# Where the cached keys of the sample attention are multiplied: in the prompt attention's stage or in the mLSTM's stage

## The diff under test

The eight key steps go from the prompt attention into the merged stage, each as one piece, two ahead of the mLSTM's first head and six among its heads. The turning and masking of the sample's queries go to the head of the merged stage, the sample softmax behind the third head's start, and the value steps later. Four buffers serve keys and values, instead of three and four; only the first two key tiles are loaded in the prompt attention. The prompt attention gets two PSUM buffers for scores and for outputs (before, one a kind of unit and one), its scores of unit i + 2 go between transposes and values of unit i, and three small tiles get a place of their own.

```diff
@@ -665,14 +665,7 @@
     xrow = sb(mid, "xrow", [MH, 6, P])
...
     kv0, kv1 = sb(kvs, "kv0", [P, AH * NKEY]), sb(kvs, "kv1", [P, AH * NKEY])
-    sqk = sb(kvs, "sqk", [P, 6, P])
-    qmask = sb(kvs, "qmask", [P, 3, NB, P])
-    psA = pb(kvs, "psA", [P, 2, 512])
     s_kv = [sem(kvs, f"s_kv{i}") for i in range(4)]
-    s_used = sem(kvs, "s_kv_used")
-    s_t, s_te, s_qm = (sem(kvs, n) for n in ("s_trans", "s_trans_out", "s_qmask"))
-    kv2 = sb(ap, "kv2", [P, AH * NKEY])
-    KEYS = (kv0, kv1, kv2)
     zat = za[:, :, :].rearrange("p t (c n) -> p c t n", c=3)
@@ -682,12 +675,10 @@
     WIDE = (P, 2 * P)
...
     pT = xT[:, :, :].rearrange("p k n -> p (k n)")[:, 0:6 * SEQ].rearrange("p (a n) -> p a n", a=2)
-    xspare = xT[:, :, :].rearrange("p k n -> p (k n)")[:, 6 * SEQ:6 * SEQ + 24]
-    nmx, lsum, rl = (xspare[:, 8 * i:8 * i + 8] for i in range(3))
+    nmx, lsum, rl = sb(ap, "nmx", [P, 8]), sb(ap, "lsum", [P, 8]), sb(ap, "rl", [P, 8])
     psTR = pb(ap, "psTR", [P, 2, 512])
-    psS = (pb(ap, "psS0", [P, 512]), pb(ap, "psS1", [P, 1024]))
-    psO = pb(ap, "psO", [P, 512])
-    SEGS = ((0, 0, 0, 1, 0), (1, 0, 1, 4, 1), (0, P, 5, 2, 2))
+    psS = pb(ap, "psS", [P, 2, 1024])
+    psO = pb(ap, "psO", [P, 2, 512])
 
@@ -701,41 +692,12 @@
         @block.sync
...
             sp.dma_start(cb[:, :], cb_in).then_inc(s_cb, 16)
-            for b in range(NB):
-                if b == 2:
-                    sp.wait_ge(s_cb, 16)
-                if b >= 3:
-                    sp.wait_ge(s_used, b - 2)
-                sp.dma_start(KEYS[b % 3][:, :], KT_cache[b].rearrange("d h k -> d (h k)")).then_inc(s_kv[b % 3], 16)
-            for b in range(2):
-                sp.wait_ge(s_used, 7 + b)
-                sp.dma_start(KEYS[b][:, :], VK[b].rearrange("k t n -> k (t n)")).then_inc(s_kv[b], 16)
+            for i, kv in enumerate((kv0, kv1)):
+                sp.dma_start(kv[:, :], KT_cache[i].rearrange("d h k -> d (h k)")).then_inc(s_kv[i], 16)
 
...
         def _(pe):
-            def sample_turned(n):
-                for i in range(3):
-                    last = pe.transpose(psA[:, 1, i * P:(i + 1) * P], zaw[:, 3 * n + i, :], ident)
-                last.then_inc(s_t, 1)
-
-            def key_part(b, seg):
-                if seg == 1:
-                    pe.wait_ge(s_kv[b % 3], 16 * (b // 3 + 1))
-                bank, at, t0, nt, g = SEGS[seg]
-                pe.wait_ge(s_qm, 2 + g)
-                keys = KEYS[b % 3][:, :].rearrange("p (h k) -> p h k", h=AH)
-                for j in range(AH):
-                    last = pe.matmul(psA[32 * j:32 * j + 32, bank, at:at + nt * P], qmask[:, g, b, 32 * j:32 * j + 32],
-                                     keys[:, j, t0 * P:(t0 + nt) * P], start=(b == 0 and bank == 1), stop=(b == NB - 1),
-                                     skip_group_check=True)
-                if seg == 2:
-                    last.then_inc(s_used, 1)
-
-            sample_turned(0)
             for hd in range(12):
-                if hd == 2:
-                    pe.wait_ge(s_te, 1)
-                    sample_turned(1)
                 if hd >= 2:
@@ -750,11 +712,11 @@
                 if i >= 2:
...
                 for g in range(3):
-                    last = pe.matmul(psS[jt][:, g * WIDE[jt]:(g + 1) * WIDE[jt]], head_of(0, 4 * g + hs)[:, jt, :],
+                    last = pe.matmul(psS[:, i % 2, g * WIDE[jt]:(g + 1) * WIDE[jt]], head_of(0, 4 * g + hs)[:, jt, :],
                                      head_of(1, 4 * g + hs)[:, 0:jt + 1, :], start=True, stop=True)
...
 
-            def turned_weights(i):
+            def values(i):
                 hs, jt = UNITS[i]
@@ -764,35 +726,21 @@
                         a = g * WIDE[jt] + s * P
...
                 last.then_inc(s_pt, 1)
-
-            def values(i):
-                hs, jt = UNITS[i]
+                if i + 2 < len(UNITS):
+                    scores(i + 2)
                 pe.wait_ge(s_pe, i + 1)
-                if i >= 1:
-                    pe.wait_ge(s_oe, i)
+                if i >= 2:
+                    pe.wait_ge(s_oe, i - 1)
                 for g in range(3):
...
                         a = g * WIDE[jt] + s * P
-                        last = pe.matmul(psO[:, 0:P], za[:, s, 2 * AW + (4 * g + hs) * AD:2 * AW + (4 * g + hs + 1) * AD],
+                        last = pe.matmul(psO[:, i % 2, 0:P], za[:, s, 2 * AW + (4 * g + hs) * AD:2 * AW + (4 * g + hs + 1) * AD],
                                          pT[:, i % 2, a:a + P], start=(g == 0 and s == 0), stop=(g == 2 and s == jt))
...
             for i in range(len(UNITS)):
-                if i + 2 < len(UNITS):
-                    scores(i + 2)
-                if i >= 1:
-                    key_part(i - 1, 1)
-                if i == 7:
-                    key_part(7, 1)
-                turned_weights(i)
-                if i >= 1:
-                    key_part(i - 1, 0)
-                    key_part(i - 1, 2)
-                if i == 7:
-                    key_part(7, 0)
-                    key_part(7, 2)
                 values(i)
@@ -828,31 +776,17 @@
 
...
         def _(dve):
-            def sample_out(n):
-                dve.wait_ge(s_t, n + 1)
-                dve.tensor_copy(sqk[:, 3 * n:3 * n + 3, :].rearrange("p a b -> p (a b)"), psA[:, 1, 0:3 * P]).then_inc(s_te, 1)
-
-            def queries(g):
-                dve.wait_ge(s_te, 1)
-                dve.tensor_tensor(qmask[:, g, :, :], sqk[:, g, :].unsqueeze(1).to_broadcast([P, NB, P]),
-                                  CBc("bcol").rearrange("p (b f) -> p b f", b=NB), ALU.mult).then_inc(s_qm, 1)
-
-            sample_out(0)
             dve.wait_ge(s_stored, stored_prompt)
...
                 dve.tensor_copy(turned_of(hd), psTR[:, hd % 2, :].rearrange("p (c t n) -> p c t n", c=2, t=2)).then_inc(s_qe, 1)
-                if hd == 3:
-                    sample_out(1)
-                if hd == 5:
-                    dve.memset(psA[:, 0, 0:3 * P], 0.0).then_inc(s_qm, 1)
             dve.wait_ge(s_cb, 16)
...
                 dve.wait_ge(s_ov, i + 1)
-                dve.tensor_copy(hBT[:, hs, jt * P:(jt + 1) * P], psO[:, 0:P]).then_inc(s_oe, 1)
+                dve.tensor_copy(hBT[:, hs, jt * P:(jt + 1) * P], psO[:, i % 2, 0:P]).then_inc(s_oe, 1)
 
@@ -862,19 +796,15 @@
                 if i >= 2:
...
                 n, at = 3 * WIDE[jt], (0, 3 * P)[jt]
-                dve.scalar_tensor_tensor(out=sS[:, i % 2, 0:n], in0=psS[jt][:, 0:n], scalar=SCALE,
+                dve.scalar_tensor_tensor(out=sS[:, i % 2, 0:n], in0=psS[:, i % 2, 0:n], scalar=SCALE,
                                          in1=CBc("amask")[:, at:at + n],
...
 
-            queries(0)
             masked(0)
             masked(1)
-            queries(1)
             for i in range(len(UNITS)):
-                if i == 1:
-                    queries(2)
                 dve.wait_ge(s_ex, i + 1)
@@ -893,6 +823,8 @@
 
...
     xct = sb(ap, "xct", [P, 3 * 2 * MD])
+    sqk = sb(ap, "sqk", [P, 6, P])
+    qmask = sb(ap, "qmask", [P, 3, NB, P])
     ssS = sb(ap, "ssS", [P, SKEY])
@@ -934,10 +866,9 @@
             j -= heads
...
 
-    psA2 = pb(ap, "psA2", [P, 512])
-    psA3 = (psA[:, 0, :], psA[:, 1, :], psA2[:, :])
-    psV = psA[:, :, :].rearrange("p a (b e) -> p (a b) e", e=AD)
-    psN = psA2[:, 3 * P:4 * P]
+    psA = pb(ap, "psA", [P, 3, 512])
+    psV = psA[:, 0:2, :].rearrange("p a (b e) -> p (a b) e", e=AD)
+    psN = psA[:, 2, 3 * P:4 * P]
     psTR = pb(ap, "mTR", [P, 512])
...
@@ -962,6 +894,7 @@
     s_cq = sem(ap, "s_cq")
...
 
+    SEGS = ((0, 0, 0, 1, 0), (1, 0, 1, 4, 1), (0, P, 5, 2, 2))
     PC_ = lambda q, t, hd: colsb[:, 8 * q + 4 * t + hd:8 * q + 4 * t + hd + 1]
@@ -979,26 +912,22 @@
                     sp.dma_start(place, CT[i, :, j:j + heads].rearrange("p h k v -> p (h k v)")).then_inc(s_ct[i % 4], 16)
...
 
-            def value_tile(b):
-                if b >= 4:
-                    sp.wait_ge(s_used, NB + b - 3)
-                sp.dma_start(KV[b % 4], VK[b].rearrange("k t n -> k (t n)")).then_inc(s_kv[b % 4], 16)
-
             sp.wait_ge(s_stored, n_stored[0])
-            value_tile(2)
-            value_tile(3)
-            state_tile(0)
-            value_tile(4)
-            value_tile(5)
-            state_tile(1)
-            sp.wait_ge(s_nm, 1)
-            state_tile(2)
-            sp.wait_ge(s_new, 1)
-            sp.wait_ge(s_rowd, 1)
-            sp.dma_start(nrow, n_rows).then_inc(s_ld, 16)
-            sp.dma_start(ntok, n_tok).then_inc(s_ld, 16)
-            value_tile(6)
-            value_tile(7)
+            for i in range(2, 2 * NB):
+                if i >= 4:
+                    sp.wait_ge(s_used, i - 3)
+                src = KT_cache[i].rearrange("d h k -> d (h k)") if i < NB else VK[i - NB].rearrange("k t n -> k (t n)")
+                sp.dma_start(KV[i % 4], src).then_inc(s_kv[i % 4], 16)
+                if i == 9:
+                    state_tile(0)
```

(116 more changed lines are left out.)

## What the kernel has to compute

```python
# sample attention, for each of 3 groups; 4 heads of 128, b = 8 sequences
kf = jnp.concatenate([kbuf, k], axis=1)
vf = jnp.concatenate([vbuf, v], axis=1)
kg, vg = kf[:, idx], vf[:, idx]           # window // dilation + 1 keys
s = jnp.einsum('bthe,btjhe->bthj', q, kg) * (E ** -0.5)
p, l, lse = masked_softmax_stats(s, valid)
o = jnp.einsum('bthj,btjhe->bthe', p, vg) / l[..., None]
# prompt attention: the same over 256 tokens with a banded mask
# mLSTM: chunkwise scores, state C, normaliser n, per head
```

## Baseline

| what | value |
|---|---|
| median of 3 runs | 1545.78 us (1543.25 to 1546.66) |
| profiled execution | 1546.33 us, span 1544.5 us |
| TensorE matmuls busy | 1463.8 us (95%) |
| VectorE / ScalarE busy | 640.3 us (41%) / 219.4 us (14%) |
| mean granted TensorE clock | 0.982 |
| DMA | 584.07 MB, mean 378 GB/s |
| prompt attention | from 298 to 356 us |
| merged stage | from 356 to 450 us |

### Profiler output for the unedited kernel

The page is one execution under the profiler, slowest core; times in us unless marked ns, Lnnn a source line. Parts: engine busy times, 40 slices in busy tenths (PEclk is TensorE's granted clock), DMA queues, the critical chain, the costliest instruction groups (busy, mean ns, idle before and its releaser), DMA issues.

```text
span 1544.5 us, 20176 instructions
## 1 busy us (share of the span) xinstructions
PE 1463.8 (95%) x8087; PEld 694.7 (45%) x8087; DVE 640.3 (41%) x1041; ACT 219.4 (14%) x401; POOL 0.3 (0%) x5
## 2 busy tenths in 40 slices
PE   7999999987989999999999999999999999999987
PEld 5777777655644443333333333333333333333333
DVE  6565565452356332333333333323323323323344
ACT  3101110221210121101101101101101101101114
POOL 0000000000000000000000000000000000000000
PEclk9999999996989999999999999999999999999999
DMA  5999999786789958999999999999999999999970
GB/s 215 369 384 360 383 388 381 298 331 272 275 328 404 428 204 354 400 428 428 428 429 428 428 429 429 429 429 428 428 429 428 429 428 429 429 429 428 428 327 32
DMA packets 49119, 584.07 MB, mean 378 GB/s; under 512 B 6124, under 2 KB 8656, under 8 KB 12208
## 3 DMA queue, kind: packets, MB, share of 16 engines
q1 hardware_dynamic: 46760, 573.91, 89.7%
q10 hardware_dynamic: 2312, 9.48, 1.5%
HBM read 569.70 MB, written 67.80 MB: 413 GB/s over the span
## 4 chain that ended last, share of the span: by engine, by line
PE 50%; DMA 12%; ACT 1%; DVE 1%; issue 0%; SPq 0%; DVEq 0%
PE eG L1985 12%; PE eL L1985 12%; PE eY L2027 12%; DMA ring<-w 12%; PE eA L1961 4%; PE eS L2011 3%; PE eC L2016 1%; ACT hBT L2070 1%; PE eA L1969 1%; PE eY L1992 1%; PE eB L2000 1%; PE eG L2221 0%; PE eY L2221 0%; PE eL L2221 0%; PE eC L2221 0%; PE eG L1976 0%
## 5 line engine op out<-in xcount | busy, mean ns | idle before, releaser
L1985 PE MATMUL eG<-ring,hBT 128*64 128x512 f32 x1008 | 262.5, 599 | 2.0 <-DMA ring<-w 1.9
L1985 PE MATMUL eL<-ring,hBT 128*64 128x512 f32 x1008 | 259.0, 592 | 0.0
L2027 PE MATMUL eY<-ring,hBT 128*64 128x512 f32 x1024 | 233.9, 598 | 22.0 <-ACT hBT L2070 22.0
L2139 DVE SCALAR_TENSOR_TENSOR h<-eS,rgg,h 128x512 f32<-128x512 f32 (+1 forms) x192 | 135.0, 743 | 208.9 <-PE eS L2011 205.0
L2112 DVE TENSOR_SCALAR xT<-eG 128x512 f32<-128x512 f32 x32 | 22.1, 691 | 301.1 <-PE eL L1985 301.1
L1985 PEld LDWEIGHTS eL<-ring,hBT 128*64 128x64 f32 x1008 | 72.4, 137 | 143.9 <-issue 143.9
L465 PE MATMUL psT<-whi,xhi 128*128 128x512 f32 x328 | 132.7, 405 | 0.7 <-DVE wlo L362 0.7
L2027 PEld LDWEIGHTS eY<-ring,hBT 128*64 128x64 f32 x1024 | 67.9, 136 | 144.5 <-issue 114.9
L465 PE MATMUL psT<-wlo,xhi 128*128 128x512 f32 x328 | 128.6, 392 | 0.0
L465 PE MATMUL psT<-whi,xlo 128*128 128x512 f32 x328 | 127.7, 389 | 0.0
L1985 PEld LDWEIGHTS eG<-ring,hBT 128*64 128x64 f32 x1008 | 66.2, 136 | 129.1 <-issue 120.4
(11 more groups left out here) (451 smaller groups left out, 1293.2 us busy)
## 6 DMA issues: line engine op xcount, KB each, us to landing
ring<-w SPq DMA_DIRECT2D x190, 2048.0 KB, 18.3
wraw<-w_in SPq DMA_DIRECT2D x42, 1024.0 KB, 8.3
k_s<-cache_k SPq DMA_DIRECT2D x8, 2040.0 KB, 13.3
v_s<-cache_v SPq DMA_DIRECT2D x8, 2040.0 KB, 13.1
kv<-KT_cache SPq DMA_DIRECT2D x8, 1792.0 KB, 9.6
ring<-CT ACTq DMA_DIRECT2D x8, 1024.0 KB, 13.4
C_s<-ring SPq DMA_DIRECT2D x8, 1024.0 KB, 19.0
k_s<-cache_k SPq DMA_DIRECT2D x4, 2032.0 KB, 12.2
```

What stands on the lines that cost most here:

```text
L1985: last = pe.matmul(ps[64 * hh:64 * hh + 64, :], xgT[:, k % 4, (k // 4) * CAP:(k // 4 + 1) * CAP], src[:, c, col:col + 512], start=False, s ...
L2027: last = pe.matmul(pY[64 * hh:64 * hh + 64, :], acT[:, k % 4, (k // 4) * CAP:(k // 4 + 1) * CAP], ring[:, c, col:col + 512], start=False, ...
L2139: dve.scalar_tensor_tensor(out=x, in0=pSc[c][0:R, :], scalar=rgg[0:R, t:t + 1], in1=x, op0=ALU.mult, op1=ALU.add).then_inc(S["acc"], 1)
```

## On the chip

The kernel needs nearly the same time, 0.35% less.

| | before | after |
|---|---|---|
| median of 20 runs each | 1547.9 us (1543.25 to 1551.03) | 1542.72 us (1538.7 to 1544.87) |
| ratio, 95% interval | 1 | 0.9965 (0.9957 to 0.9973) |
| profiled execution, span | 1546.33 us, 1544.5 us | 1542.83 us, 1541.0 us |
| mean granted clock | 0.982 | 0.988 |

The kernel became 0.35% faster, 5.2 us between the medians, where 2 us slower was forecast.

The account below looks back on a forecast made before the run. TensorE was taken as busiest where the change acts, with VectorE's chain showing in the prompt attention. About 12 us saved there and 14 us added in the merged stage made 2 us slower: likeliest 1548 us, range 1540 to 1555.

Parts of the forecast that it names:

- The prompt attention gets 12 us shorter: Prompt attention without key steps: 3 us from pairs of units, 7 us at its end, two query masks of 1.22 us.
- VectorE's chain for a pair of units: Prompt attention without key products: VectorE's dependent scores, mask, maximum, scaling and transposes set a pair at 8.7 us.
- The columns come 2 us later: Merged stage's lead-in, from its first matmul: three masks (3.7 us), two copies and a memset delay the columns about 2 us.
- Two key steps hide in the lead-in's waits, six are bare: 12 us behind the columns: Merged stage: two key steps fit waits of 4.4 and 3.0 us; six, 12.5 us, go among matmuls that hardly wait.
- Small waits for tiles: Merged stage: six more key tiles of 1792 KB load there, paced by four buffers; small waits, already in the range.
- The other side: the steps hide in the waits and the clock stays at full, 1541 us: Merged stage: waits hide all key steps, clock stays full, only 7 us are added, kernel 1541 us; faster given 0.26.

## Afterwards

### Why the prediction was wrong

**The main cause.** The kernel became 5.2 us faster (ratio 0.9965) because the change brought a load of 128 bytes, the mLSTM's initial state m, out from behind two tiles of 1792 KB. In the kernel before, VectorE waited 4.2 us for it at the head of the merged stage, and TensorE 4.4 us behind VectorE. With that load alone moved to the front in the kernel before, and the key steps left where they were, the kernel took 1542.5 us, ratio 0.9968 (0.9957 to 0.9979): the whole gain. With the load put behind two tiles in the changed kernel it took 1552.1 us, ratio 1.0036 (1.0023 to 1.0049). Moving the key steps by itself is thus worth nothing where the load comes early (0.9965 beside 0.9968). Where it comes late the moved steps measured 0.4% slower, but not all of that is explained: counted from the merged stage's start, the changed kernel's profiled execution has the output products 3.9 us later with the load late than with it early, while the medians are 9.4 us apart.

Step by step, as the prediction had it:

- *The prompt attention gets 12 us shorter.* Right in size: 13.2 us. Half right in the reason. It called the matmuls of the key steps the price, with 3.2 us of waiting for a tile beside them. Leaving out 9.5 of their 16.6 us in the kernel before moved the merged stage by 0.7 us only, as TensorE then stood for the last key tile until 349.05 us; leaving out the matmuls and half of each tile but the first moved it by 12.4 us. Matmuls and transfers covered each other there, and the change removed both. VectorE's chain for a pair of units was put at 8.7 us. A pair took 7.9 us in the changed kernel, and 7.0 us in the kernel before with most key matmuls and half of the tiles left out, so the chain was mis-sized by at least 1.7 us.
- *The columns come 2 us later, since masks and copies stand ahead of them on VectorE.* (The columns are the small matmuls that turn the mLSTM's gate rows into columns; its first head waits for them.) This is the step that failed. They came 1.4 us sooner after the stage's start (11.1 us, before 12.5). Of the 5.5 us between the forecast (+2) and the profiled executions (-3.5), 3.4 lie here. The prediction took TensorE's wait of 4.4 us, which VectorE ended, for a wait on VectorE's work and did not ask what VectorE waited for. With the load treated alike in both kernels the step holds: late in both, the columns came after 15.3 us instead of 12.5, 2.8 more; early in both, after 11.1 us instead of 8.2, 2.9 more.
- *Two key steps hide in the lead-in's waits, six are bare: 12 us behind the columns.* 10.6 us. Close as a sum, but the six are not bare: with 8.9 of the 16.5 us of key matmuls left out of the merged stage the output products, which follow it, began only 4.6 us earlier; with half of key tiles 2 to 7 left out too, 6.2 us. In the first of these runs TensorE's waits for VectorE and ScalarE grew by 2.6 us and those for transfers by 1.1. From 380 to 446 us the changed kernel moves 27.31 MB of value tiles, states and weights at 414 GB/s, with the transfers full. Which part of the 10.6 us is due to value tiles that now load later was not measured by itself.
- *Small waits for tiles.* Put at almost nothing, they were 5.6 us for a value tile and 3.9 us for the output weights. Behind the first the clock was 0.50 from 408 to 412 us; as the kernel before also ran at 0.50 from 416 to 420 us, no extra cost is put down to this.
- *The other side: the steps hide in the waits and the clock stays at full, 1541 us.* The time came out near this by luck, for another reason: the clock did not stay at full, it was 0.77 and 0.72 from 348 to 368 us. Idle matmuls that kept it at 1.00 from 360 to 368 us in the kernel before brought the columns no sooner (12.9 us, before 12.5).

Why the small load was late: it is issued by the same engine, into the same queue, as the tiles. The Trainium skill, "DMA: Bandwidth & Descriptors", section "Queues, rings and completion order", says that each of the 16 engines takes a ring's descriptors in order. The traces agree: issued 2.8 us behind two tiles it was first used 8.4 us after its issue, and VectorE waited 4.2 us; issued into an idle queue it was there before it was asked for, at most 6.1 us later; and put 0.9 us behind two key tiles in the changed kernel it was first used 10.4 us after its issue. Whether it would have come sooner through another engine's queue was not run.

Of the 5.4 us that the profiled execution had gained at the first expert product, 1.9 were gone at the end (span 3.5 us shorter). The medians show 5.2 us.

### What to carry to other kernels

Where the releaser of a long wait is an engine, look up what that engine itself waited for at that time, before its time is counted as work: here one line, a wait for a load of 128 bytes, held the sign of the result. Issue the small loads that a stage's first arithmetic needs ahead of the large ones, a stage early. When a change moves work, list also the loads whose place in their queue it changes.

### What the hardware showed that was not expected

A load of 128 bytes took 8.4 us from issue to use behind two tiles of 1792 KB. Taking 9.5 us of matmuls out of the prompt attention moved its end by 0.7 us, and half of seven tiles with them 12.4 us. Taking 8.9 us of matmuls out of the merged stage moved its end by 4.6 us, half of six tiles (5.4 MB) by nothing, and both together 6.2 us. Of 192 matmuls that took 16.5 us, 38 left in place took 7.6 us, nearly half: a share of the instructions is no share of the time. The granted clock differed between executions in the same code: 1.00 and 0.64 from 338 to 348 us.
